# A gated recurrence with its decay as an exponential, and its rows handed to the branch product one by one

## What was changed

- The decay is computed as Exp of the gate with a scale of -8 softplus, and the input factor as (1 + a) sqrt(t); the reciprocals and the two products with them go. Tanh moves behind the eight Exp. The scan writes to the place of t.
- The product of the input gate and the convolution goes row by row ahead of the tanh; the floor is applied row by row.
- Multiply by GELU, high part and low part are made row by row, and TensorE waits for the rows of its first half product one by one.
- ACT makes the high parts of the weight slots in slot order between the rows and the merged rows, and the last slot's low part is made by DVE in place of POOL.

```diff
--- before.py
+++ after.py
...
@@ -2548,17 +2548,19 @@
             cols = SLOTS[MIX + n].shape[-1]
             return raw(n)[:, 0:SLOTS[MIX + n].shape[1] * cols].rearrange("p (k n) -> p k n", n=cols)
 
-        def pe_split_t(pe, dst, w, j, hi, lo):
+        def pe_split_t(pe, dst, w, j, hi, lo, ready=None):
             for k in range(KD):
+                if ready is not None:
+                    nxt(pe, ready)
                 mm = three(pe, dst[:, :], [x[:, k, j * P:(j + 1) * P] for x in w], (hi[:, k, :], lo[:, k, :]),
                            k == 0, k == KD - 1)
             return mm
 
-        def pe_half(pe, n, j, w, hi, lo):
+        def pe_half(pe, n, j, w, hi, lo, ready=None):
 
             if n:
                 nxt(pe, f"d_taken{j}")
-            pe_split_t(pe, bank[j], w, j, hi, lo).then_inc(S("d_ps0" if j == 0 else "slots_used"), 1)
+            pe_split_t(pe, bank[j], w, j, hi, lo, ready).then_inc(S("d_ps0" if j == 0 else "slots_used"), 1)
 
         def half_ready(e, n, j):
 
@@ -2665,10 +2667,8 @@
                     pe_half(pe, n, j, w, hT_hi, hT_lo)
             for n in range(REC_W, OUT2):
                 w = mix_parts(pe, n)
-                if n == REC_W:
-                    nxt(pe, "rec_ready")
                 for j in range(2):
-                    pe_half(pe, n, j, w, rec_hi, rec_lo)
+                    pe_half(pe, n, j, w, rec_hi, rec_lo, "rec_ready" if (n, j) == (REC_W, 0) else None)
             pe_out2(pe)
 
         def exps(act, u):
@@ -2741,20 +2741,16 @@
                     half_ready(act, n, j)
                     nxt(act, "l_scan")
                     act.activation(l_gy[:, m, :], bank[j][:, :], ACT.Gelu_apprx_tanh).then_inc(S(f"d_taken{j}"), 1)
-            for m in range(KD):
-                nxt(act, "l_rec")
-                act.activation(rec_hi[:, m, :], l_r(m), ACT.Copy).then_inc(S("rec_high"), 1)
-                if m == 0:
-                    mix_high(act, REC_W + 2)
-            mix_high(act, REC_W + 3)
+                    nxt(act, "l_rec")
+                    act.activation(rec_hi[:, m, :], l_r(m), ACT.Copy).then_inc(S("rec_high"), 1)
             for n in range(4):
-                if n < 3:
-                    mix_high(act, OUT2 + n)
+                mix_high(act, REC_W + 2 + n)
                 nxt(act, "m_merged")
                 for m in (2 * n, 2 * n + 1):
                     i = act.activation(merged_hi[m], merged[:, m, :], ACT.Copy)
                 i.then_inc(S("m_high"), 1)
-            mix_high(act, OUT2 + 3)
+            for n in (2, 3):
+                mix_high(act, OUT2 + n)
 
         def act_gate(act, n, j, dst):
             half_ready(act, n, j)
@@ -2845,6 +2841,9 @@
                 if n > REC_W:
                     dve_merged(dve, n - REC_W - 1)
             dve_merged(dve, 3)
+            n = N_MIX - 1
+            dve.wait_ge(S("mix_high"), SPLIT.index(n) + 1 + before("mix_high"))
+            dve.tensor_tensor(low(n), raw(n), high(n).bitcast(F32), ALU.subtract).then_inc(S("last_low"), 1)
 
         def dve_merged(dve, n):
             nxt(dve, "m_high")
@@ -2855,7 +2854,7 @@
         def pool_mix(pool):
 
             for n in range(N_MIX):
-                if n in SPLIT:
+                if n in SPLIT and n < N_MIX - 1:
                     mix_low(pool, n)
                 for step in (2 * n - 4, 2 * n - 3):
                     u = at_step(step - 2) if step >= 2 else None
@@ -2954,6 +2953,7 @@
         rec_lo = region(6144, 4096, "p (m t) -> p m t", base=split["hid_high"], t=T)
         l_c = region(29856, 8)
         l_e, l_z, l_p, l_s = (region(29864 + 8 * i, 8) for i in range(4))
+        l_a = l_e
 
         def l_r(m):
             return region((22560 if m < 4 else 10240) + 512 * (m % 4), T)
@@ -3015,13 +3015,15 @@
                 act.activation(l_gx[:, m, :], bank[2 + 2 * j][:, :], ACT.Sigmoid, bias=col2("lru_b_x_2", m))
                 act.activation(l_t[:, m, :], bank[3 + 2 * j][:, :], ACT.Sigmoid, bias=col2("lru_b_a_2", m))
                 act.drain().then_inc(S("l_gates"), 1)
-
-                act.activation(l_t[:, m, :], l_t[:, m, :], ACT.Tanh, scale=l_c[:, m:m + 1])
-            act.drain().then_inc(S("l_tanh"), 1)
+            for m in range(KD):
+                act.activation(l_r(m), l_t[:, m, :], ACT.Exp, scale=l_a[:, m:m + 1])
+            act.drain()
+            for m in range(KD):
+                act.activation(l_t[:, m, :], l_t[:, m, :], ACT.Tanh, scale=l_c[:, m:m + 1]).then_inc(S("l_tanh"), 1)
 
         def act_roots(act):
-            nxt(act, "l_mixed")
             for m in range(KD):
+                nxt(act, "l_mixed")
                 act.activation(l_q[:, m, :], l_t[:, m, :], ACT.Sqrt).then_inc(S("l_sqrt"), 1)
 
         def act_coefficients(act):
@@ -3040,6 +3042,7 @@
             dve.tensor_tensor(l_s, l_z, l_s, ALU.add)
             dve.drain()
             dve.tensor_scalar(l_c, l_s, 4.0, None, ALU.mult)
+            dve.tensor_scalar(l_a, l_s, -8.0, None, ALU.mult)
             dve.drain().then_inc(S("l_c"), 1)
 
         def dve_attn(dve, ms):
@@ -3053,24 +3056,22 @@
                    .then_inc(S("m_attn"), 1)
 
         def dve_lru(dve):
-            nxt(dve, "l_tanh")
-            dve.tensor_scalar(l_t, l_t, 1.0e-30, None, ALU.max)
-            dve.tensor_tensor(l_gx, l_gx, l_xc, ALU.mult)
-            dve.drain().then_inc(S("l_mixed"), 1)
+
             for m in range(KD):
-                dve.tensor_scalar(l_r(m), l_t[:, m, :], -1.0, -1.0, ALU.mult, ALU.add)
+                dve.wait_ge(S("l_gates"), m + 1 + before("l_gates"))
+                dve.tensor_tensor(l_gx[:, m, :], l_gx[:, m, :], l_xc[:, m, :], ALU.mult)
+            dve.drain()
+            for m in range(KD):
+                nxt(dve, "l_tanh")
+                dve.tensor_scalar(l_t[:, m, :], l_t[:, m, :], 1.0e-30, None, ALU.max).then_inc(S("l_mixed"), 1)
             dve_attn(dve, (0, 1))
             for m in range(KD):
-                dve.drain()
-                dve.reciprocal(l_r(m), l_r(m))
-                dve.drain()
                 nxt(dve, "l_sqrt")
-                dve.scalar_tensor_tensor(l_t[:, m, :], l_t[:, m, :], -1.0, l_r(m), ALU.add, ALU.mult)
-                dve.scalar_tensor_tensor(l_q[:, m, :], l_r(m), -2.0, l_q[:, m, :], ALU.mult, ALU.mult)
+                dve.scalar_tensor_tensor(l_q[:, m, :], l_r(m), 1.0, l_q[:, m, :], ALU.add, ALU.mult)
                 dve.drain()
                 dve.tensor_tensor(l_q[:, m, :], l_q[:, m, :], l_gx[:, m, :], ALU.mult)
                 dve.drain().then_inc(S("l_scan"), 1)
-                dve.tensor_tensor_scan(l_r(m), l_t[:, m, :], l_q[:, m, :], 0.0, ALU.mult, ALU.add)
+                dve.tensor_tensor_scan(l_t[:, m, :], l_r(m), l_q[:, m, :], 0.0, ALU.mult, ALU.add)
                 if m < 3:
                     dve_attn(dve, (2 * m + 2, 2 * m + 3))
             dve.drain()
@@ -3079,11 +3080,11 @@
                     dve.wait_ge(S("d_taken0"), SPLIT.index(YR + m // 2) + 1 + before("d_taken0"))
                 else:
                     dve.wait_ge(S("d_taken1"), SPLIT.index(YR + m // 2) + 1 + before("d_taken1"))
-                dve.tensor_tensor(l_r(m), l_r(m), l_gy[:, m, :], ALU.mult).then_inc(S("l_rec"), 1)
-            for m in range(KD):
+                dve.tensor_tensor(l_r(m), l_t[:, m, :], l_gy[:, m, :], ALU.mult).then_inc(S("l_rec"), 1)
+                dve.drain()
                 nxt(dve, "rec_high")
-                dve.tensor_tensor(rec_lo[:, m, :], l_r(m), rec_hi[:, m, :].bitcast(F32), ALU.subtract)
-            dve.drain().then_inc(S("rec_ready"), 1)
+                dve.tensor_tensor(rec_lo[:, m, :], l_r(m), rec_hi[:, m, :].bitcast(F32), ALU.subtract)\
+                   .then_inc(S("rec_ready"), 1)
 
         def pe_out2(pe):
             nxt(pe, "d_taken0")
@@ -3092,7 +3093,10 @@
 
             def down(i):
                 n = OUT2 + i
-                pe.wait_ge(S("mix_low"), SPLIT.index(n) + 1 + before("mix_low"))
+                if i < 3:
+                    pe.wait_ge(S("mix_low"), SPLIT.index(n) + 1 + before("mix_low"))
+                else:
+                    nxt(pe, "last_low")
                 nxt(pe, "m_low")
                 return [x.rearrange("p (k n) -> p k n", n=D) for x in (high(n), low(n))]
```

More of the change, by code:

```diff
@@ L136, in build @@
             "l_conv": ("g_Xs", 10 * c), "m_attn": ("g_w", v), "l_gate_ps": ("g_nw", v), "l_gates": ("g_v", v),
-            "l_tanh": ("g_vnew", v), "l_floor": ("g_out", v), "l_sqrt": ("g_o_taken", v), "m_attn_ps": ("g_osq", 1),
+            "l_tanh": ("g_vnew", v), "last_low": ("g_out", v), "l_sqrt": ("g_o_taken", v), "m_attn_ps": ("g_osq", 1),
             "l_gelu": ("g_oss", 1), "ffn1_free": ("g_Ml", 10 * c), "ffn1_gu": ("g_T", 12 * c),
```

## The computation

```python
def rg_lru_branch(xr, conv_w, conv_b, w_x, b_x, w_a, b_a, a_param):
    xc = conv(xr) + conv_b                      # causal, width 4
    gate_x = sigmoid(einsum(xh, w_x) + b_x)
    gate_a = sigmoid(einsum(xh, w_a) + b_a)
    log_a = -LRU_C * gate_a * softplus(-a_param)      # LRU_C = 8
    a = jnp.exp(log_a)
    b = jnp.sqrt(-jnp.expm1(2.0 * log_a)) * (gate_x * xc)
    # h[t] = a[t] * h[t-1] + b[t]
    ...
rec = rg_lru_branch(...) * jax.nn.gelu(yr)
rec_d = rec @ w_rec_branch[l]
gates = jax.nn.sigmoid(gl).reshape(B, S, N_BRANCHES, D_MODEL)
merged = gates[:, :, 0] * attn_d + gates[:, :, 1] * rec_d
h = h + rms_norm_2(merged @ w_out[l], mix_norm_post[l])
```

## Where the time went without the edit

| | |
|---|---|
| measured times | 2577.74, 2583.43, 2583.14 us; median 2583.14 |
| profiled execution | 2579.5 us, span 2577.7 us |
| mean granted TensorE clock | 0.948 of full speed |
| PE busy | 2364.3 us, 92% of the span |
| DVE, ACT, POOL busy | 895.6, 633.0, 620.4 us |
| share of the chain that ended last | PE 84%, DVE 6%, ACT 3%, issue 2%, DMA 2% |

### Its profile

One profiled execution on the slowest core, in us unless ns is written; L12 is line 12 of the kernel. 1 busy time (PEld: TensorE's weight loads), 2 busy tenths in 40 slices (PEclk: granted clock), 3 DMA queues, 4 the chain that ended last, 5 costly groups with the idle time before them and its releaser, 6 DMA issues.

```text
span 2577.7 us, 30715 instructions
## 1 busy us (share of the span) xinstructions
PE 2364.3 (92%) x12267; PEld 1889.2 (73%) x12268; DVE 895.6 (35%) x1332; ACT 633.0 (25%) x968; POOL 620.4 (24%) x228
## 2 busy tenths in 40 slices
PE   7997879978489999998999997999999977999998
PEld 5644458864479999986888776888866766788786
DVE  4265544421441111133223105232636944122302
ACT  2023323330210000023222123233333223222212
POOL 0023013310200000002443433433412422444332
PEclk7999779989699999998999998999999989999999
DMA  8121510000316888831322222223323213222322
GB/s 286 61 70 49 163 66 1 1 1 0 108 50 227 293 294 293 293 114 49 98 83 97 93 103 83 95 69 115 102 71 106 92 56 98 82 86 94 98 82 90
DMA packets 220357, 277.97 MB, mean 108 GB/s; under 512 B 9703, under 2 KB 199107, under 8 KB 220260
## 3 DMA queue, kind: packets, MB, share of 16 engines
q1 hardware_dynamic: 211744, 267.49, 31.4%
q10 hardware_dynamic: 7140, 4.87, 0.7%
q0 software_dynamic: 1376, 4.26, 0.5%
HBM read 272.36 MB, written 4.24 MB: 107 GB/s over the span
## 4 chain that ended last, share of the span: by engine, by line
PE 84%; DVE 6%; ACT 3%; issue 2%; DMA 2%; DVEq 1%; ACTq 1%; POOL 1%; POOLq 0%
PE bank L2220 43%; PE bank L1864 9%; PE bank L1872 5%; PE bank L626 3%; PE bank L594 2%; PE bank L1512 2%; PE bank L1302 2%; PE bank L442 1%; PE bank L1621 1%; PE bank L2981 1%; PE bank L1295 1%; PE bank L3000 1%; DMA ring<-in_ffn_w_down 1%; PE bank L614 1%; PE bank L910 1%
## 5 line engine op out<-in xcount | busy, mean ns | idle before, releaser
L2220 PE MATMUL bank<-hT_high_split,ring_split 128*128 128x512 f32 x2496 | 799.6, 400 | 8.1 <-DVEq L2322 5.6
L2220 PEld LDWEIGHTS bank<-hT_high_split,ring_split 128*128 128x128 f32 x2496 | 472.0, 189 | 121.9 <-DVEq L2322 6.4
L2204 POOL TENSOR_TENSOR ring_split<-ring,ring_split 128x2048 fp32r<-128x2048 f32 x66 | 305.3, 4627 | 920.7 <-ACT ring_split L2199 920.7
L2220 PE MATMUL bank<-hT_split,ring_split 128*128 128x512 f32 x1248 | 493.2, 395 | 0.0
L2199 ACT ACTIVATE ring_split<-ring 128x2048 fp32r<-128x2048 f32 x108 | 206.9, 1916 | 710.4 <-DMA ring<-in_ffn_w_up 196.2
L2539 POOL TENSOR_TENSOR ring_split<-ring,ring_split 128x2048 fp32r<-128x2048 f32 x42 | 194.8, 4640 | 382.9 <-ACT ring_split L2199 382.9
L2220 PEld LDWEIGHTS bank<-hT_split,ring_split 128*128 128x128 f32 x1248 | 236.1, 189 | 57.2 <-issue 0.2
L2220 PE MATMUL bank<-ring_split,hid_high_split 128*128 128x512 f32 x784 | 251.2, 398 | 7.8 <-DVE hid_low_split L2332 7.1
L1864 PE MATMUL bank<-arena,ring 128*128 x2048 | 235.9, 276 | 5.3 <-issue 5.3
L1864 PEld LDWEIGHTS bank<-arena,ring 128*128 128x128 f32 x2048 | 233.2, 193 | 5.4 <-issue 5.4
L2220 PEld LDWEIGHTS bank<-ring_split,hid_high_split 128*128 128x128 f32 x784 | 148.1, 189 | 45.2 <-DVE hid_low_split L2332 8.0
(11 more groups left out here) (445 smaller groups left out, 2752.7 us busy)
## 6 DMA issues: line engine op xcount, KB each, us to landing
ring<-in_w_in SPq DMA_DIRECT2D x45, 1024.0 KB, 5.1
ring<-in_w_gate SPq DMA_DIRECT2D x32, 1024.0 KB, 5.4
ring<-in_w_up SPq DMA_DIRECT2D x32, 1024.0 KB, 8.0
ring<-in_w_down SPq DMA_DIRECT2D x32, 1024.0 KB, 7.4
ring<-in_ffn_w_gate SPq DMA_DIRECT2D x22, 1024.0 KB, 5.4
ring<-in_ffn_w_up SPq DMA_DIRECT2D x22, 1024.0 KB, 5.3
ring<-in_ffn_w_down SPq DMA_DIRECT2D x22, 1024.0 KB, 4.9
ring<-in_w_ada SPq DMA_DIRECT2D x16, 1024.0 KB, 5.2
```

The costliest lines, as they stand in the source:

```text
L2204: pool.tensor_tensor(low(n), raw(n), high(n).bitcast(F32), ALU.subtract)\
L2220: mm = pe.matmul(dst, left[l], right[r], start=start and n == 0, stop=stop and n == 2)
```

## Expected

The prediction took TensorE to bound the stage. Pause 16.0, lower clock 2.6 and second wait 2.3, less 0.8 of remaining waiting, gave 20.1 us gained and 2563 us, range 2556 to 2571.

## On the chip

The kernel now needs 1.1% less time.

| | before | changed |
|---|---|---|
| median | 2583.05 us (2577.74 to 2583.43, 4 runs) | 2554.11 us (2551.81 to 2557.29, 4 runs) |
| ratio | | 0.9893, 95% interval 0.9879 to 0.9907 |
| span of the profiled execution | 2577.7 us | 2550.0 us |
| PE / DVE / ACT / POOL busy | 2364.3 / 895.6 / 633.0 / 620.4 us | 2355.4 / 851.8 / 639.6 / 616.3 us |
| mean granted clock | 0.948 | 0.953 |

The kernel is 28.9 us faster by the medians, 27.7 us by the two spans. For the stage in which the change acts I use one length throughout: from the first matmul of the second gates (GL1), as the chain of waits splits it, to the first ACT read of the finished output product (L2361). Before it ran from 1969.32 to 2156.34, 187.0 us.

A forecast was written before the change was run, and what follows sets the result against it.

The forecast's parts named there:

- TensorE's pause of 16 us: Between GELU projection and recurrent branch product: TensorE's 16.02 us stand goes, as rows 0 to 5 are split during the projection.
- the lower clock behind it: First 25.00 us after the pause: 97 matmuls ran below full granted clock, costing another 2.6 us that would be gained.
- a second wait of 2.3 us: TensorE's 2.27 us wait on DVE line 2841: most goes, as merged copies pass ahead of a weight slot in flight.
- The waiting left over: End of the projection: row 7 ready near 2064, asked for about 2063.8; 0.5 to 1 us left, 0.8 in the sum.
- The POOL hold: Last two rows: an elementwise DVE operation meeting a GpSimd one stretches to its end, about 2059.7 us.
- the extra Exp passes: On ScalarE: the added Exp passes end before its next weight slot and cost nothing.
- The part behind the stage: ffn2, behind the stage: bound by TensorE, it moves up whole.
- The other side: One-by-one hand-over between three engines holds back GELUs and weight splits, returns the 20 us, ends at 2586 us; slower: chance 0.02.

## Looking back

### Why the time fell more than was predicted

The prediction said: TensorE's pause of 16 us ahead of the branch product goes because the rows can be split during the projection, once DVE is done with the scans early; with the lower clock behind it and a second wait of 2.3 us this gives 20.1 us, 2563 us, between 2556 and 2571. The time was 2554.11 us, 28.9 us less than before. The direction and the mechanism were right; the sum was 3.2 us too small, and the range left too little room for the spread between executions.

**The main cause.** Before, TensorE stood for 16.02 us between the GELU projection and the recurrent branch product, because the high and low parts of the eight recurrence rows were made behind the last GELU, seven of the high parts also behind a weight slot still in flight; seven of the eight low parts then ended together at 2074.78. After the change six of the eight rows are ready before the projection ends and the last arrives as TensorE reaches it; of the pause at most 0.1 us is left. It takes both halves of the change: with the new arithmetic alone the kernel took 2580.92 us, as before (2580.7), with a pause of 16.32 us; with the new hand-over and slot order but the old reciprocals it took 2574.11 us, with a pause of 13.93 us in the projection. The stage from the second gates to the end of the output product took 187.0 us before, 187.2 and 180.1 us in those two, and 163.6 us with the whole change. How the 16 us divide between the order of the rows, the slot in flight and the POOL operation beside the low parts was not separated by a run.

**The pause and the clock behind it.** "16.0 + 2.6 us" held: the 144 matmuls after the pause took 36.26 us at a granted clock of 0.93 on average, where now, at 1.00, 144 x 134.53/576 = 33.6 us would do, a difference of 2.6 us. In the projection ahead of the pause the granted clock was 1.00; in this stage the lower level came only after TensorE had stood still. By the Trainium skill's page "TensorE: Matmul & The Clock Gate", section "Part 1: The HAM clock gate (the "warmup" mystery)", idleness halves the clock from 2.4 to 1.2 GHz and work restores it; the starts 0.43 us apart right after a pause and 0.23 us apart later agree.

**The waiting left over.** The prediction left "0.5 to 1 us of waiting" for the last row, row 7. It was ready 4.8 us after the end of the projection, just as TensorE came to it, and TensorE stood for some 0.1 us. That term, 0.8 us in the sum, was mis-sized by 0.7 us. Handing the rows over one by one does carry weight: with TensorE made to wait for all eight rows up front, the pause was 4.67 us and cost another 2.8 us of clock.

**The POOL hold.** The prediction had a DVE operation that meets a GpSimd (POOL) one stretch to its end, and this held for the one it was used for: the multiply of row 6, with two inputs in SBUF, took 4.75 us instead of 0.69 us and ended at 2055.77, 0.6 us after the POOL operation beside it. The Trainium skill's page "SBUF — State Buffer", section "🔬 SBUF: two separate sides", calls this an exclusive lock, for DVE operations with two SBUF inputs against GpSimd ones that read SBUF; the trace agrees, as the multiply with one input in a PSUM bank at 2065.81 took its usual 0.69 us beside a POOL operation that ran to 2066.35.

**The slot order.** Before, TensorE stood a second time, for 2.27 us ahead of the last weight slot of the branch product, since ACT made the high parts of the merged rows behind a weight slot still in flight. The prediction that most of this goes with the new order held, but two terms were left out of its sum. The lower clock behind that wait had cost 1.8 us: the 48 matmuls took 13.00 us, against 48 x 134.53/576 = 11.2 us now. And 0.61 us of waiting for POOL at the output product went too. Putting the old order, and the last low part on POOL, back into the changed kernel lengthened the stage by 3.6 us. With these the stage adds up: 16.0 + 2.6 + 2.3 + 1.8 + 0.6 = 23.3 of the 23.4 us. The prediction's 20.1 us is this sum without the last two terms and with 0.8 us taken off.

**What was to cost or change nothing.** The prediction gave the extra Exp passes no cost, and they had none: the Exp and tanh groups ended at 1950.2, and ACT's next weight slot came at 1956.29. The part behind the stage was to move up whole, and it did, to 0.2 us: 421.4 us before, 421.6 us after.

**The step that failed.** Two steps of the prediction fell short. The first is the sum: it put the lower clock behind the second wait and the wait for POOL at nothing, which measured 1.8 and 0.6 us, and it counted 0.8 us of waiting that was some 0.1 us. Without these errors it would have said 23.3 us and 2559.8 us, which is still inside the range. The second is the range: 2556 to 2571 us allowed for errors in the sum, but hardly for the spread between executions of one kernel, 11.9 us over 19 runs of the kernel before (2574.08 to 2585.99), where the first three had lain within 5.7 us.

**The rest of the gain.** 23.4 us below the kernel before is 2559.7 us. The other 5.5 us lie outside the stage, 4.5 us of them, in the two traces, ahead of it. Nothing shows them to be the work of the change: in seven traces of kernels whose matmuls are the same up to there, the gate product began between 1909.0 and 1918.1 us and took 27.73 or 29.43 us. In the 12 us around its start the granted clock was 1.00 in the first trace of the changed kernel, with 27.73 us, and 0.86 in the kernel before, with 29.43 us. The changed kernel, measured once more, began it at 1918.1 us, later than the kernel before at 1912.4, and had 0.86 and 29.43 us as well; it took 2561.29 us in that execution and 2556.88 us in the median, with the stage again at 163.6 us. Over all sets the eight times of the changed kernel have a median of 2555.45 us and the 30 of the kernel before 2581.86 us, 26.4 us apart. So it is in part chance that this set fell outside the range. Why the stages ahead differ from one execution to the next was not tried.

**The other side.** The prediction's way to a slower kernel was that the hand-over row by row holds back the GELUs, which returns the 20 us (that is 2583 us; it wrote 2586). With the reciprocals kept this is what happened, to the extent of the 13.93 us in the projection; that kernel still took 2574.11 us, under the 2580.7 us of the kernel before. Without them the last scan begins 13 us before the first GELU. The GELUs still wait for rows now and then (one stood 4.8 us behind a row that POOL held), but in the projection TensorE never stood for one.

### What to carry to other kernels

Work that is off the critical path by its duration can still forbid the schedule that removes a pause: ask what a shorter side chain would allow, and not only what it saves. A consumer with 0.7 us of work for each row needs the rows one by one, in an order that never puts a ready row behind a transfer in flight. Size a gain in the stage where the change acts, where it repeated to 0.1 us here, and give the range of the whole time the spread between executions as well. Behind every wait that a change removes, look for the stretch at a lower clock and count it too.

### What the runs showed of the hardware

- Among the longer pauses the clock cost did not grow with the pause: 16.02 us of standing in the kernel before cost 2.6 us behind it, 13.93 us with the reciprocals kept cost 2.6 us (312 matmuls in 75.48 us, against 72.9 us), 4.67 us with TensorE waiting for all eight rows cost 2.8 us. Waits of 2.27 us in the kernel before and 2.46 us in the one with the new arithmetic alone cost 1.8 us each (48 matmuls in 13.00 us, against 11.2 us), and one of 2.35 us with the old slot order put back only 0.2 us (11.45 us). What tells the last one from the other two was not tried.
- An Exp group behind the sigmoids cost one table load of 1.28 us, and the tanh group behind it none. The Trainium skill's page "ScalarE: Activation LUTs", section "What ACT_TABLE_LOAD costs", gives about 1283 ns for one; the trace agrees.
